# Attention scores issued one projection tile earlier in a two-block transformer kernel

### Which function is being tuned?

```python
def dilated_attention_mixer(x, w_in, w_out):
    B, S, _ = x.shape
    proj = (x @ w_in).reshape(B, S, N_GROUPS, 3, ATTN_HEADS, ATTN_HEAD_DIM)
    pos = jnp.arange(S)
    outs, lses = [], []
    for g, (window, dilation) in enumerate(DILATED_PATTERNS):
        q = rotary(proj[:, :, g, 0], pos)
        k = rotary(proj[:, :, g, 1], pos)
        o, lse = dilated_window_attention(q, k, proj[:, :, g, 2], window, dilation)
        outs.append(o)
        lses.append(lse)
    wts = jax.nn.softmax(jnp.stack(lses, axis=0), axis=0)
    o = jnp.einsum('gbsh,gbshe->bshe', wts, jnp.stack(outs, axis=0).astype(F32))
    return o.reshape(B, S, ATTN_HEADS * ATTN_HEAD_DIM).astype(x.dtype) @ w_out

# in dilated_window_attention, for each block of queries (kk, vv: the block and the one before)
    s = jnp.einsum('znqhe,znkhe->znhqk', qb, kk).astype(F32) * (E ** -0.5)
    s = jnp.where(valid[None, :, None], s, -jnp.inf)
    m = jnp.max(s, axis=-1, keepdims=True)
    p = jnp.exp(s - m)
    l = jnp.sum(p, axis=-1, keepdims=True)
    o = jnp.einsum('znhqk,znkhe->znqhe', (p / l).astype(v.dtype), vv)
```

### What does the change do?

In each of the three engines' programs the work on the scores of block b moves from step 2b+1 to step 2b: the score matmuls on TensorE (behind the transposes of block b-1, ahead of the projection tile of the step), the exponentials on ScalarE (behind the weight split of the step, ahead of the copy of its tile), and mask and maximum on VectorE (behind the copies of block b-1, ahead of the weight split). Transposes stay in steps 2, 4, 6 and 8, and the products with the values in steps 3, 5, 7 and 9.

```diff
@@ -787,7 +787,7 @@
                     if attend:
                         if j in (2, 4, 6, 8):
                             turn2(pa, j // 2 - 1)
-                        if j in (1, 3, 5, 7):
+                        if j in (0, 2, 4, 6):
                             scores2(pa, old, j // 2)
                         if j in (3, 5, 7, 9):
                             values2(pa, old, (j - 3) // 2)
@@ -1167,7 +1167,7 @@
                         value_out(p, sub, j - 2)
                     if attend and joins(p, j):
                         mix_weights(pa)
-                    if attend and j in (1, 3, 5, 7):
+                    if attend and j in (0, 2, 4, 6):
                         b = j // 2
                         near = NEAR2[b]
                         act.wait_ge(max2_ready, TB * pa + b + 1)
```

### Where does the old version spend its time?

The page is one execution under the profiler, slowest core; times in us unless marked ns, Lnnn a source line. Parts: engine busy times, 40 slices in busy tenths (PEclk is TensorE's granted clock), DMA queues, the critical chain, the costliest instruction groups (busy, mean ns, idle before and its releaser), DMA issues.

```text
span 2480.2 us, 28343 instructions
## 1 busy us (share of the span) xinstructions
PE 2267.5 (91%) x10166; PEld 1748.6 (71%) x10166; DVE 1357.8 (55%) x1988; ACT 924.0 (37%) x1334; POOL 262.9 (11%) x217
## 2 busy tenths in 40 slices
PE   5787788999998899999998789999989978999997
PEld 3511456788886788888887568888757765888885
DVE  7999565544444556666665454234258874433433
ACT  5400332322222555556554153133154433422322
POOL 4477003000004000000000100000100001000000
PEclk9898888999999999999999899999999988999999
DMA  3100011222223222212221212222211211222221
GB/s 144 38 0 0 26 68 68 85 93 94 102 82 104 77 77 81 82 65 80 80 79 40 85 68 98 88 102 88 90 34 68 76 48 54 102 102 85 102 98 38
DMA packets 32217, 185.50 MB, mean 75 GB/s; under 512 B 4752, under 2 KB 5008, under 8 KB 13456
## 3 DMA queue, kind: packets, MB, share of 16 engines
q1 hardware_dynamic: 27216, 176.17, 20.3%
q10 hardware_dynamic: 2880, 6.20, 0.7%
q0 software_dynamic: 2048, 2.17, 0.3%
HBM read 180.26 MB, written 2.10 MB: 74 GB/s over the span
## 4 chain that ended last, share of the span: by engine, by line
PE 75%; DVE 10%; issue 5%; ACT 4%; DVEq 3%; POOL 3%; ACTq 0%; DMA 0%; POOLq 0%
PE ps L516 14%; PE ps L517 14%; PE ps L518 14%; PE ps L833 5%; PE ps L835 5%; PE ps L834 5%; POOL prod L456 3%; PE ps L573 2%; PE ps L539 1%; PE ps L541 1%; PE ps L540 1%; DVE f_run L1937 1%; PE ps L771 1%; PE ps L767 1%; PE ps L754 1%
## 5 line engine op out<-in xcount | busy, mean ns | idle before, releaser
L516 PE MATMUL ps<-x_hi,w_lo 128*128 128x512 f32 x1024 | 403.5, 394 | 21.3 <-DVE u L1513 10.2
L517 PE MATMUL ps<-x_lo,w_hi 128*128 128x512 f32 x1024 | 401.6, 392 | 0.0
L518 PE MATMUL ps<-x_hi,w_hi 128*128 128x512 f32 x1024 | 401.4, 392 | 0.0
L970 ACT ACTIVATE w_hi<-raw 128x2048 fp32r<-128x2048 f32 x122 | 233.1, 1910 | 422.2 <-PE ps L518 361.5
L1346 DVE TENSOR_TENSOR w_lo<-raw,w_hi 128x2048 fp32r<-128x2048 f32 x122 | 285.0, 2336 | 96.9 <-ACT w_hi L970 96.6
L516 PEld LDWEIGHTS ps<-x_hi,w_lo 128*128 128x128 f32 x1024 | 194.3, 190 | 67.3 <-DVE w_lo L1346 22.5
L516 PE MATMUL ps<-hid_hi,w_lo 128*128 128x512 f32 x602 | 234.2, 389 | 0.0
L518 PE MATMUL ps<-hid_hi,w_hi 128*128 128x512 f32 x602 | 234.2, 389 | 0.0
L517 PE MATMUL ps<-hid_lo,w_hi 128*128 128x512 f32 x602 | 234.2, 389 | 0.0
L833 PE MATMUL ps<-x_hi,w_lo 128*128 128x512 f32 x560 | 226.0, 404 | 6.5 <-DVE w_lo L1819 6.5
L518 PEld LDWEIGHTS ps<-x_hi,w_hi 128*128 128x128 f32 x1024 | 194.0, 189 | 40.9
(11 more groups left out here) (344 smaller groups left out, 3604.2 us busy)
## 6 DMA issues: line engine op xcount, KB each, us to landing
raw<-w_attn_in SPq DMA_DIRECT2D x32, 1024.0 KB, 4.8
raw<-w_gate_up SPq DMA_DIRECT2D x22, 1024.0 KB, 4.8
raw<-w_up_a SPq DMA_DIRECT2D x16, 1024.0 KB, 4.8
raw<-w_down_a SPq DMA_DIRECT2D x16, 1024.0 KB, 4.7
raw<-w_up_h SPq DMA_DIRECT2D x16, 1024.0 KB, 4.8
raw<-w_down_h SPq DMA_DIRECT2D x16, 1024.0 KB, 4.8
raw<-w_hgrn_in SPq DMA_DIRECT2D x8, 1024.0 KB, 4.8
raw<-w_down SPq DMA_DIRECT2D x8, 768.0 KB, 4.3
```

What stands on the lines that cost most here:

```text
L516: pe.matmul(o, w_lo[:, slot, a:a + P], hi[:, k, :], start=k == 0, stop=False)
L517: pe.matmul(o, w_hi[:, slot, a:a + P], lo[:, k, :], start=False, stop=False)
L518: last = pe.matmul(o, w_hi[:, slot, a:a + P], hi[:, k, :], start=False, stop=k == st.kc - 1)
L970: act.activation(w_hi[:, slot, :], raw[:, slot, :], ACT.Copy).then_inc(whi_ready, 1)
```

### How long did it take before?

| what | value |
|---|---|
| time, median of 3 runs | 2488.95 us (2482.01 to 2489.04) |
| profiled execution, its own time | 2482.01 us |
| its span in the trace | 2480.2 us |
| busy share of TensorE (PE) | 91% |
| busy share of VectorE (DVE) | 55% |
| busy share of ScalarE (ACT) | 37% |

### What happened to the run time?

The edit cost 1.0% of the run time.

The changed kernel took 2511.5 us (median; 2506.82 to 2512.15) against 2485.9 us for the kernel before (four executions of each): a ratio of 1.010, 95% interval 1.0077 to 1.0122, 25.6 us slower. The direction was forecast; the loss is twice the 12.8 us of the forecast, and the time lies above its range.

What follows compares the result with a forecast made beforehand. The prediction took TensorE to bound the loop, busy for all 66.00 us of a head pair. It summed 7.8 + 2.0 + 3 = 12.8 us, taking 2488.95 to about 2501.5 us, range 2492 to 2509 us.

Steps and rivals of the forecast that it cites:

- The wait at the loop's borders: At six head-pair borders in the loop, TensorE waits about 1.3 us each for the last rotated key tile: 7.8 us.
- What the change can save in the loop: Inside the loop TensorE has hardly a wait to remove, so the two-tile distance hides nothing not hidden already.
- The first border: At the first border the wait moves from w_lo, until 869.43, to the rotation's end at 871.41: 2.0 us more.
- The last pass: Projection-free last pass: up to 2.2 us of waits won, transposes ahead of scores cost about 3; estimated 3 us slower.
- The way to no slowdown: Border rotation comes early enough, last pass wins 2.2 us: about 2487 us; chance of within 0.3% was 0.20.
- the heavier even steps of VectorE and ScalarE: Evenly numbered steps of VectorE become heavier, but weight splits have a spare tile: no new stall expected in the loop.

### Why the forecast had the direction right and the size wrong

The main cause of the 25.6 us is the place of block 0's scores. Moved ahead of tile 0, they make TensorE, which sets the pace of the loop, wait for the last rotated key tile at every border between head pairs (1.27 us at each of the six in the loop, 3.89 us at the first), and behind most of these waits the clock falls, which costs another 1.6 us each time in the loop. With VectorE's rotation put ahead of its weight split in that one step, and all scores left in their new places, the kernel took 2487.59 us, a ratio of 0.9997 (0.9985 to 1.0009) to the kernel before.

- **The wait at the loop's borders: right.** The forecast read 1.3 us at each of six borders from the distance between the place of the scores ahead of tile 0 and the end of the rotation, and from the wait that the last pass had already. The trace shows 1.27 us at each. What the change can save in the loop was also read rightly as next to nothing: 0.1 us for each pass, 65.35 in place of 65.47 us, when only blocks 1 to 3 were moved.
- **The first border: the wait right, its cost not.** 2.0 us more were forecast, and the wait grew from 1.92 to 3.89 us. The stretch grew by 3.0 us, as more matmuls behind it ran at the lower clock. In two further executions with the same order there (one with the loop's waits filled by added matmuls, one with the last pass put back to the old order) it was 1.3 us shorter, with the same wait.
- **What failed: a wait was charged at its own length only.** The forecast assumed that TensorE goes on behind each 1.27 us wait at the speed that it had before. Behind four of the six waits of the profiled execution the matmuls of tile 0 start 0.43 us apart in place of 0.23 (the granted clock at 1.2 GHz in place of 2.4). Nine steps of them cost 1.6 us more, so a pass with such a border takes 68.27 us, one without the fall 66.67 and one of the kernel before 65.47. With the last pass put back to the old order, the clock fell in all six stretches of the loop. With the six waits of the loop filled, each by six added matmuls, the clock stayed at 1.00 at all six borders, the scores starting no earlier, and the kernel took 2502.41 us, 9.1 us less than the change alone, 6.4 us of which the loop shows. So the term missing from the sum is 6.4 us (four falls) to 9.6 us (six). The trace of the kernel before showed the like, behind its wait for `w_lo` at the first border and behind the very 1.27 us wait from which the forecast took its size:

```profile
869.49 0.50 PE L833 MATMUL ps<-x_hi,w_lo 128*128 128x512 f32 x1 [1.92 <-DVE w_lo L1819]
...
871.37 0.63 PE L834 MATMUL ps<-x_lo,w_hi 128*128 128x512 f32 x1
871.79 0.63 PE L835 MATMUL ps<-x_hi,w_hi 128*128 128x512 f32 x1
...
1330.86 0.49 PE L739 MATMUL ps<-qkv 64*128 64x128 f32 x4 [1.27 <-DVE qkv L1830]
...
1331.73 1.06 PE L780 MATMUL ps<-consts,qkv 128*128 128x128 f32 x4
```

  The matmuls from 871.37 on last 0.63 us, and the four transposes at 1331.73 take 1.06 us; the same four take 0.66 us in the profiled execution of the changed kernel, where the clock didn't fall behind this last wait. The Trainium skill, "TensorE: Matmul & The Clock Gate", section "Terms", names 4 of 8 pulses as half rate and puts the penalty at the throttled time times the share of pulses held back, thus half of it here. The trace agrees: of the 3.20 us from 1081.40 to 1084.60, at a granted clock of 0.50, half is 1.6 us, and the nine steps take 3.64 us in place of 2.05.
- **The last pass: the sign right, the path and the size not.** 3 us were forecast, from transposes that stand ahead of the next scores in the chain, with up to 2.2 us of waits won against them. The pass became 6.0 us longer. The wait for the exponentials fell from 4.9 to 3.1 us, as was forecast in kind, but the cost came by another way: the wait of the output's transposes (L819) for `x_lo` grew from 1.6 to 6.8 us. In the even steps ScalarE's rounding of the output tile (`x_hi`) stands behind the exponentials and holds up VectorE's `x_lo`, and each next output transpose waits for that, as in these rows of the changed kernel:

```profile
1364.71 0.48 ACT L1178 ACTIVATE p<-ps,o_class 128x256 f32<-128x256 f32 x1
...
1365.16 0.61 ACT L973 ACTIVATE x_hi<-ps 128x512 fp32r<-128x512 f32 x1
...
1365.80 0.69 DVE L1350 TENSOR_TENSOR x_lo<-ps,x_hi 128x512 fp32r<-128x512 f32 x1 [2.48 <-ACT x_hi L973]
...
1366.55 1.12 PE L819 MATMUL ps<-consts,o_tok 128*128 128x128 f32 x4 [3.45 <-DVE x_lo L1350]
```

  The waits together are 3.4 us longer. The rest goes with the clock, whose mean over the pass fell from 0.91 to 0.84. With the last pass alone in the old order it took 37.7 us from first scores to last values, against 42.6 in the changed kernel and 36.6 in the kernel before. How much of the remaining 1.0 us is the clock was not told apart. The size varies too: with the wait in the loop filled, the same last pass was 1.8 us shorter.
- **The way to no slowdown: rightly held to be weak.** The forecast named as such a rotation that comes early because score work is gone ahead of it, with 2.2 us of waits won in the last pass. The rotation did not come earlier: it ended 1.82 us behind the start of the last value matmuls in both kernels (1003.40 and 1079.95 us). The chain from tile 7 over its copies, the weight split and the rotation kept its length; its order on VectorE, with the rotation ahead of the split, is what took the wait away. Nor do the heavier even steps of VectorE and ScalarE stall the loop, as was forecast: with blocks 1 to 3 in the even steps and block 0 in its old place, TensorE is busy for 66.00 of 66.00 us, and the kernel took 2490.22 us (ratio 0.9995 to 1.0027).

By the trace the terms are 3.0 us at the first border and in its pass, 13.5 us in the passes behind the six loop borders (7.6 us of waits, 6.4 us of clock, 0.5 us won) and 6.0 us in the last pass: 22.5 us, and 25.7 us with a fall at all six. That this is close to the 25.6 us measured doesn't show six falls in each execution, as the code that is the same in both kernels differs by some us from one execution to another.

### What carries over to other kernels?

When a piece of work moves earlier on the engine that sets the pace, look for the last input that it needs and for when that is ready, at the border of the loop above all; where an engine beside it does two things ahead of that input, putting the needed one first can take the whole wait away (2511.5 to 2487.6 us here). Price a new wait of TensorE not by its length alone: look in the trace of the kernel before for matmuls behind a wait of like length, and see whether they run at the lower clock. One such row is a warning and not a price: the same wait can be followed by a fall in one execution and by none in another.

### What was not expected of the hardware?

A single idle time of 1.27 us, in a stretch that is otherwise busy throughout, was followed by a fall of the granted clock in four of six places in one execution and in all six of another, each worth 1.6 us, while the same stretch filled with added matmuls had none. A longer wait, of 1.92 us at the first border, was followed by a fall in the kernel before and by none with blocks 1 to 3 moved, where the order at that border is the same. The 1.27 us waits were alike to 0.01 us, so whether the clock falls behind one can't be read from its length; what decides it was not tried.
